# Norms: the vector engine scales two tiles ahead of the low parts, and 16 spare products stand behind one sum of squares

**Trace summary.** The page is one execution under the profiler, slowest core; times in us unless marked ns, Lnnn a source line. Parts: engine busy times, 40 slices in busy tenths (PEclk is TensorE's granted clock), DMA queues, the critical chain, the costliest instruction groups (busy, mean ns, idle before and its releaser), DMA issues. The chain is left out here.

```text
span 2207.6 us, 27065 instructions
## 1 busy us (share of the span) xinstructions
PE 2074.7 (94%) x9574; PEld 1637.3 (74%) x9574; DVE 1237.0 (56%) x1910; ACT 915.3 (41%) x1418; POOL 288.8 (13%) x380
## 2 busy tenths in 40 slices
PE   8999889999999999999999989888987998999997
PEld 6656546888888677688888867777765676888886
DVE  3666437788677646765664344667556534333333
ACT  4433544444422434444443245556447534222222
POOL 0033311000000101000000002666420001000000
PEclk9999999999999999999999999999998999999999
DMA  5211002566445322223333212111110022333321
GB/s 180 85 58 39 1 29 91 168 192 196 154 154 162 112 86 83 80 79 98 99 99 108 98 48 67 29 39 39 52 45 0 1 85 68 97 100 98 114 92 51
DMA packets 52627, 191.82 MB, mean 87 GB/s; under 512 B 5792, under 2 KB 8512, under 8 KB 52288
## 3 DMA queue, kind: packets, MB, share of 16 engines
q1 hardware_dynamic: 44672, 163.07, 23.1%
q0 software_dynamic: 7344, 27.27, 3.9%
q10 hardware_dynamic: 528, 0.40, 0.1%
HBM read 187.05 MB, written 3.67 MB: 86 GB/s over the span
## 5 line engine op out<-in xcount | busy, mean ns | idle before, releaser
L196 PE MATMUL psum<-xH,w_hi 128*128 128x512 f32 x1800 | 728.5, 405 | 36.6 <-DVE xL L1385 20.3
L196 PE MATMUL psum<-xL,w_hi 128*128 128x512 f32 x1800 | 711.5, 395 | 0.0
L196 PE MATMUL psum<-xH,w_lo 128*128 128x512 f32 x1800 | 710.8, 395 | 0.0
L166 DVE TENSOR_TENSOR w_lo<-w_raw,w_hi 128x1024 fp32r<-128x1024 f32 (+1 forms) x273 | 356.9, 1307 | 374.9 <-ACT w_hi L160 374.6
L160 ACT ACTIVATE w_hi<-w_raw 128x1024 fp32r<-128x1024 f32 (+1 forms) x273 | 303.3, 1111 | 410.3 <-PE psum L196 407.7
L196 PEld LDWEIGHTS psum<-xH,w_hi 128*128 128x128 f32 x1800 | 343.9, 191 | 138.4 <-DVE xL L1385 35.8
L196 PEld LDWEIGHTS psum<-xH,w_lo 128*128 128x128 f32 x1800 | 344.1, 191 | 73.8
L196 PEld LDWEIGHTS psum<-xL,w_hi 128*128 128x128 f32 x1800 | 344.5, 191 | 70.7 <-issue 3.1
L196 PE MATMUL psum<-hidH,w_hi 128*128 128x512 f32 x528 | 206.2, 391 | 0.0
L196 PE MATMUL psum<-hidH,w_lo 128*128 128x512 f32 x528 | 205.4, 389 | 0.0
L196 PE MATMUL psum<-hidL,w_hi 128*128 128x512 f32 x528 | 205.4, 389 | 0.0
(11 more groups left out here) (322 smaller groups left out, 2523.6 us busy)
## 6 DMA issues: line engine op xcount, KB each, us to landing
w_raw<-in_up SPq DMA_DIRECT2D x132, 512.0 KB, 3.5
w_raw<-in_down SPq DMA_DIRECT2D x48, 704.0 KB, 4.0
mod_raw<-in_mod POOLq DMA_DIRECT2D x48, 512.0 KB, 3.9
w_raw<-in_sb_in SPq DMA_DIRECT2D x26, 512.0 KB, 3.5
w_raw<-in_ev_in SPq DMA_DIRECT2D x23, 512.0 KB, 3.6
w_raw<-in_od_in SPq DMA_DIRECT2D x20, 512.0 KB, 3.6
w_raw<-in_ev_out SPq DMA_DIRECT2D x8, 512.0 KB, 3.6
w_raw<-in_od_out SPq DMA_DIRECT2D x8, 512.0 KB, 3.5
```

Of the source, the lines that this page charges most:

```text
L166: nc.vector.tensor_tensor(w_lo[:, s % SPLIT, 0:w.cols], raw[:, s, 0:w.cols], w_hi[:, s % SPLIT, 0:w.cols].bitcast(F32), ALU.subtract).then ...
L196: mm = nc.tensor.matmul(acc, a[:, slot % SPLIT, cut], b[:, k0 + k, :], start=start and n == 0, stop=stop and n == 2)
```

**Old kernel.**

| what | value |
|---|---|
| profiled execution / its span | 2209.25 us / 2207.6 us |
| TensorE matmuls busy | 2074.7 us (94%) |
| VectorE busy | 1237.0 us (56%) |
| ScalarE busy | 915.3 us (41%) |
| GpSimd busy | 288.8 us (13%) |
| low parts of the norms, VectorE (40 in all) | 0.677 to 0.897 us each |
| TensorE's waits for low parts of the norms | 20.3 us in 19 waits |
| mean granted TensorE clock | 0.979 |

**Task.**

```python
def layer_norm(x, g, b=None):
    mu = jnp.mean(xf, axis=-1, keepdims=True)
    xc = xf - mu
    var = jnp.mean(xc * xc, axis=-1, keepdims=True)
    y = xc * lax.rsqrt(var + LN_EPS) * g + b

def rmsnorm(x, g):
    return xf * lax.rsqrt(jnp.mean(xf * xf, axis=-1, keepdims=True) + EPS) * g

def modulate(h, shift, scale):
    return h * (1 + scale) + shift

# first block, per layer
x = layer_norm(ALPHA * x + mixer(x), ln_g[layer, 0], ln_b[layer, 0])
x = layer_norm(ALPHA * x + conv_ffn(x), ln_g[layer, 1], ln_b[layer, 1])
# second block
h = modulate(rmsnorm(x, g_norm1), shift, scale)       # into its mixer
h = modulate(rmsnorm(x, g_norm2), shift2, scale2)     # into its gated feed-forward part
```

**Change tried.** In the loop that scales, the low part of tile t-2 (it was t-1) now follows the scaling of tile t. The two last centrings of a layer norm, tiles 6 and 7, go behind the scaling of tiles 3 and 4 (they were behind those of tiles 1 and 2). In the second RMS norm, the only norm that sums its squares on VectorE, isn't a layer norm and feeds a projection, TensorE issues 16 spare products behind the product that sums the squares; the eight spare products ahead of that sum stay.

```diff
                             nc.tensor.matmul(bank[2 + t][:, :], mean_of[:, :], zsum[:, :], start=False, stop=True)\
                                 .then_inc(nm["pe_centred"], 1)
+                    elif self.right:
+                        keep_clock(pe, 16)
                     return
...
-                for t in range(KD + 1):
+                for t in range(KD + 2):
...
                         nc.vector.tensor_tensor(yt[:, t % 3, 0:self.n], centred, rstd[:, 0:self.n], ALU.mult)\
                             .then_inc(nm["y"], 1)
-                        if t == 1:
-                            self.centre(dve, EARLY)
-                    if t and self.right:
-                        v = t - 1
+                    if t >= 2 and self.right:
+                        v = t - 2
                         self.full_there(dve, v)
                         dve.wait_ge(nm["high"], self.at("high", v))
                         nc.vector.tensor_tensor(self.right[1][:, v, :], self.full_of(v), self.right[0][:, v, :].bitcast(F32),
                                                 ALU.subtract).then_inc(self.ready[0], 1)
-                    if t >= 2 and self.kind == "ln":
-                        self.centre(dve, t + EARLY - 1)
+                    if t >= 3 and self.kind == "ln":
+                        self.centre(dve, t + EARLY - 3)
```

**After the run.** The edit hardly moved the run time (-0.27%).

The kernel takes 2206.38 us (median of 17 runs, 2201.14 to 2207.37) against 2211.56 us before (17 runs, 2208.61 to 2214.12). The medians lie 5.2 us apart, the means 6.1 us; the ratio, which goes by the means, is 0.9973, 95% interval 0.9966 to 0.998, so the kernel is faster. The forecast was 2213.5 us, between 2209 and 2217.

A forecast was written before the change was run, and what follows sets the result against it. The prediction took the kernel to be bound by TensorE outside the 40 low parts concerned. It summed 2211.3 + 1.6 (two RMS norms) + 0.6 (three layer norms) = 2213.5 us, between 2209 and 2217.

The forecast's parts named there:

- The later start of the RMS norms: In each of two RMS norms, a third scaling holds GpSimd up, so the first low part comes about 0.65 us later.
- The pace stays and the delay remains: RMS norms: later tile pairs carry the same work, so 0.65, perhaps 1.0 us stays in each, together about 1.6 us.
- TensorE is busy at a lowered clock and does not need them: Layer norms: later low parts come earlier, unneeded with TensorE at 0.69 clock; about 0.2 us lost each, 0.6 us in three.
- The rest of the kernel does not move: Outside the 40 low parts concerned, the kernel, bound by TensorE, was claimed to stay unchanged.
- The spare products: Second RMS norm: 16 matmuls take some 3.9 us inside a longer wait; they may lift the 0.50 clock but gain nothing.
- The 0.49 us given there: Second RMS norm: TensorE still waits 0.49 us for a low part at 1839.59, so a higher clock gains nothing.
- The way to the other side: Five norms: GpSimd not held up, low parts about 1 us earlier, clock stays up: about 2206 us; chance of faster 0.07.

**Why the prediction was wrong.**

Times of a norm are counted here from the end of the exponential that makes rstd, the factor by which VectorE scales every tile; a norm's segment runs from there to the start of the 48th product of the next projection, the last of its first two accumulators. The low part of a tile is what VectorE subtracts from the full value (of GpSimd or ScalarE) and the high part (of ScalarE), and the products of a tile start with its low part there.

The main cause of the measured 5.2 us between the medians: VectorE no longer stops ahead of the low parts. It waited 12.2 us for high parts and full values before and 3.9 us after, and the last low part of a norm comes 1.2 to 2.3 us earlier. The moved low parts alone, with nothing else changed, gave 2207.15 us against 2211.65 us; the moved centrings alone gave 2209.17 us with an interval that spans no change; the new order without the spare products gave 2206.41 us, the same as the whole change (2206.38 us). The profiled executions say the same from the first norm's exponential to the end: 1836.8 us before, 1836.7 us with the centrings moved alone, 1832.6 us with the low parts moved alone, 1829.7 us without the spare products and 1829.5 us with the whole change.

Point by point:

- **The later start of the RMS norms was right.** It was said that a third scaling in front of the first low part would hold GpSimd's first value up, so that this low part comes 0.65 us later. It came 0.51 us later (3.21 us behind the exponential, 2.70 us before). The Trainium skill, SBUF — State Buffer, section "Who interferes with whom", states that a VectorE instruction with two SBUF inputs contends with a GpSimd instruction that reads SBUF. The trace agrees: after the change the GpSimd value takes 0.77 us at the start of a layer norm, beside scalings that read PSUM, 1.14 to 2.35 us later in it, beside low parts and scalings that read SBUF, and 1.65 to 2.19 us in the RMS norms.
- **"The pace stays and the delay remains" failed.** This is the step that turned the sign. It was argued that two scalings, two low parts and one GpSimd value make up a pair of tiles in either order. They do, but in the old order VectorE stopped in every pair, for 0.6 us in the second RMS norm: 3.09 us lie between the low parts of tiles 2 and 4. In the new one GpSimd gets in while VectorE has work, and VectorE loses 0.4 us in one stretched operation: the same two lie 2.82 us apart. The first low part is 0.51 us later, the last 1.22 us earlier, and each RMS segment falls by 0.40 us, where 0.65 to 1.0 us of loss had been forecast.
- **"TensorE is busy at a lowered clock and does not need them" failed.** For the layer norms the first low part was forecast 0.1 us later (0.17 us measured). That the later low parts would come earlier was seen and put at nothing, since TensorE at 0.69 of its clock had work left. But with the clock kept full in the old order, the three layer norms still took 17.90, 18.92 and 17.89 us: the last low part, at 13.8 to 14.9 us, held the 18 products behind it. That was a second limit close behind the first. The new order takes this limit away, and the norms take 16.8 us (the second and third at full clock, the first at 0.79 over 8 us): 1.0 to 2.1 us less each, 4.3 us together, where 0.6 us of loss was forecast. With the new order but 0.66 to 0.69 of the clock, two layer norms took 17.90 and 18.13 us, so the clock is the other limit there, and with the new order and the clock kept, all three took 17.0 us.
- **"The rest of the kernel does not move" did not hold either.** In the traces 2.3 us of the gain lie in a stretch between the two RMS norms in which no instruction was changed (below).
- **The spare products came out as forecast.** They were to take 3.9 us inside TensorE's wait and gain nothing. They take 3.73 us, and without them the last norm's segment is 16.97 us against 16.98 us. The 0.49 us given there as TensorE's wait for a low part are the idle time of its weight loads; the product itself started 0.07 us behind the end of the one ahead.
- **The way to the other side had the time but half the reason.** It named about 2206 us, by low parts 1 us earlier in each of five norms and a clock that stays up, on the condition that GpSimd is not held up. GpSimd was held up all the same, and the low parts came earlier nevertheless. So its number is in part luck, and the chance of 0.07 for faster was far too small: the first low part had been followed through the new order, the last ones of the RMS norms not.

What stays open: between the 48th product of the first RMS norm and the exponential of the second one the trace after is 2.3 us shorter (485.2 us, 487.5 us before), though no instruction there was changed. All four traces with the new order of the low parts show 484.8 to 485.5 us, and with the clock kept in the old order it was 487.5 us as before; with the centrings moved alone it was 486.3 us. About 0.5 us of the 2.3 is the 49th product, which started 0.77 us behind the 48th before and 0.24 us after; VectorE finished a low part of the weights 0.14 us ahead of it before and 0.33 us ahead of it after, so before it may have waited for that part, which ScalarE and VectorE reach sooner when the norm ends sooner. A further 1.3 us or so come at two places, about 65 and 161 to 165 us behind the first RMS norm's exponential, where TensorE showed half clock before (0.50 from 1386.9 to 1388.8 and from 1481 to 1487.8 us) and, for all or part of the stretch, full clock after (1.00 from 1387.1 to 1389 and from 1485.3 to 1488 us). Why the half clock lay otherwise there, and where the rest comes from, was not tested. Why the layer norms of the profiled execution kept more clock with the whole change than with its low parts alone is open as well; without the spare products, where the norms' code is the same, they kept less too.

**What to carry to other kernels.**

When one engine waits in every step for results of two others, put one more step of its own work in front: the price is a later first result, the gain is the wait of every step, so follow the order to its last result before forecasting. Where a consumer runs slowly, do not write off an earlier supply: ask what would hold it if it ran at full speed, since two limits within a microsecond of each other hide one another, and removing one of them alone may show nothing (here the half clock: 2211.32 us against 2211.65 us). Compare traces segment by segment, from an event ahead of the change to one behind it, when the whole spans carry differences from elsewhere.

**What the runs showed of the hardware.**

A waiting GpSimd value was not always kept out until VectorE stopped. In the second RMS norm after, its value started at 1830.62 us was pending behind VectorE operations on SBUF that followed without a gap, and it finished at 1832.81 us within the VectorE operation that began at 1832.26 us and took 1.09 instead of 0.68 us. The next value took 2.19 us as well, from 1833.45 us, but there VectorE had run out of work at 1835.16 us. The Trainium skill, SBUF — State Buffer, section "SBUF: two separate sides", calls the pair of ports "an exclusive lock, not a bandwidth split"; the trace fits in that one of the two was stretched, first the GpSimd value and then the VectorE operation, and it adds that the waiting engine got its turn between two back-to-back operations of the other.

TensorE's clock fell to half without a long pause: in the first layer norm before, the granted clock was 1.00 from 365 to 375 us and 0.50 from 375.1 to 381.9 us, and between 365 and 375 us no pause of its matmuls was longer than the 1.22 us for the first low part.
